# The x1 rows of an encoder layer's mix made on GpSimd instead of VectorE, with other counts of TensorE fillers

**Profile.** One profiled execution on the slowest core, in us unless ns is written; L12 is line 12 of the kernel. 1 busy time (PEld: TensorE's weight loads), 2 busy tenths in 40 slices (PEclk: granted clock), 3 DMA queues, 4 the chain that ended last, 5 costly groups with the idle time before them and its releaser, 6 DMA issues.

```text
span 1138.8 us, 37082 instructions
## 1 busy us (share of the span) xinstructions
PE 1112.6 (98%) x15204; PEld 802.0 (70%) x15205; DVE 572.4 (50%) x1475; ACT 178.0 (16%) x373; POOL 363.5 (32%) x574
## 2 busy tenths in 40 slices
PE   8999999999999999899999999999999999999998
PEld 7889999998878777666666666666666666666653
DVE  3555355457899999733333333333333333333268
ACT  3331111123122222210000000000000000000234
POOL 0043331001000001044444444444444444444423
PEclk9999999999999999899999999999999999999999
DMA  9964231015522356999999778999979999399996
GB/s 309 331 184 149 78 111 38 19 53 157 178 97 112 110 184 253 406 391 413 411 375 413 318 277 317 413 416 411 413 284 415 408 414 416 120 372 412 377 393 271
DMA packets 105348, 319.41 MB, mean 280 GB/s; under 512 B 14476, under 2 KB 46364, under 8 KB 88903
## 3 DMA queue, kind: packets, MB, share of 16 engines
q1 hardware_dynamic: 91366, 288.08, 65.9%
q0 software_dynamic: 12480, 25.23, 6.1%
q10 hardware_dynamic: 1440, 5.24, 1.1%
HBM read 289.63 MB, written 33.61 MB: 284 GB/s over the span
## 4 chain that ended last, share of the span: by engine, by line
PE 79%; DVE 12%; DMA 2%; issue 2%; SPq 2%; ACT 1%; DVEq 0%; POOL 0%; POOLq 0%; PEldq 0%
PE banks L1967 34%; PE banks L1977 17%; PE banks L1623 4%; PE banks L1625 4%; PE banks L1624 4%; PE banks L1610 2%; PE banks L1612 2%; PE banks L1611 2%; DVE h L1328 2%; PE banks L2028 2%; PE banks L2029 2%; PE banks L1606 1%; DVE h L1331 1%; DMA sh2b<-mod_rows 1%; PE banks L1670 1%
## 5 line engine op out<-in xcount | busy, mean ns | idle before, releaser
L1967 PE MATMUL banks<-gu,xT 128*32 128x256 f32 x7168 | 408.1, 379 | 5.6 <-issue 4.1
L1967 PEld LDWEIGHTS banks<-gu,xT 128*32 128x32 f32 x7168 | 242.2, 110 | 152.4 <-issue 9.3
L1977 PE MATMUL banks<-dn,aT 128*32 128x256 f32 x3584 | 214.6, 379 | 1.4 <-DVE aT L1510 1.4
L1977 PEld LDWEIGHTS banks<-dn,aT 128*32 128x32 f32 x3584 | 121.7, 110 | 73.3 <-DVE aT L1510 1.8
L1502 DVE STREAM_TRANSPOSE xT<-xg 128x256 f32<-128x256 f32 x113 | 50.3, 445 | 240.3 <-PE banks L1967 240.3
L764 POOL DMA_INDIRECT xg<-h_rows,g_idx x116 | 128.0, 1103 | 120.8 <-POOL g_idx L761 96.4
L776 POOL DMA_INDIRECT y_rows<-y_sb,s_idx x112 | 114.7, 1024 | 112.8 <-POOL s_idx L772 99.8
L1022 ACT ACTIVATE act_s<-banks 128x128 f32<-128x128 f32 x112 | 31.1, 278 | 551.1 <-PE banks L1967 551.1
L1623 PE MATMUL banks<-hT_h,win_h 128*128 128x256 f32 x384 | 110.0, 286 | 2.0 <-ACT z2T L888 1.1
L1624 PE MATMUL banks<-hT_l,win_h 128*128 128x256 f32 x384 | 107.2, 279 | 0.0
L1625 PE MATMUL banks<-hT_h,win_l 128*128 128x256 f32 x384 | 107.2, 279 | 0.0
(11 more groups left out here) (287 smaller groups left out, 1310.2 us busy)
## 6 DMA issues: line engine op xcount, KB each, us to landing
gu<-in_w_gate_up SPq DMA_DIRECT2D x128, 1024.0 KB, 13.8
dn<-in_w_down SPq DMA_DIRECT2D x64, 1024.0 KB, 16.9
y<-y_rows SPq DMA_DIRECT2D x24, 512.0 KB, 12.7
ada_raw<-in_w_ada SPq DMA_DIRECT2D x20, 512.0 KB, 8.0
ada_raw<-in_w_ada SPq DMA_DIRECT2D x10, 1024.0 KB, 6.0
win_raw<-in_w_in SPq DMA_DIRECT2D x8, 768.0 KB, 8.9
h_rows<-h SPq DMA_DIRECT2D x12, 512.0 KB, 2.6
fin<-x_rows SPq DMA_DIRECT2D x12, 512.0 KB
```

What stands on the lines that cost most here:

```text
L1967: last = mm(ps[2][g * RB:(g + 1) * RB, 0:2 * HQ], xT[:, k * RB:(k + 1) * RB], cols[:, g], start=k == 0, stop=k == KD - 1)
L1977: last = mm(ps[3][g * RB:(g + 1) * RB, 0:DQ], aT[:, k * RB:(k + 1) * RB], dn[s][:, k, g * DQ:(g + 1) * DQ], start=k == 0, stop=k == KE - 1)
```

**Timings so far.**

| | before |
|---|---|
| median of 3 runs | 1141.16 us (1141.03 to 1141.36) |
| the profiled execution: its time | 1140.59 us |
| its span | 1138.8 us |
| TensorE matmul busy | 1112.6 us (98%) |
| VectorE busy | 572.4 us (50%) |
| ScalarE busy | 178.0 us (16%) |
| GpSimd busy | 363.5 us (32%) |
| granted TensorE clock, mean | 0.994 |
| chain that ended last | TensorE 79%, VectorE 12%, DMA 2%, others 7% |

**Reference program.**

```python
def encoder_layer(x, c, ...):
    mod = (jax.nn.silu(c) @ w_ada + b_ada).reshape(bsz, 1, N_MOD, d)
    sh1, sc1, g1, sh2, sc2, g2 = (mod[:, :, i] for i in range(N_MOD))
    h = x * (1 + sc1) + sh1
    mix = token_mixer(h, ...)                       # ends in [A|B] @ w_out
    x = layer_norm(ALPHA * x + g1 * mix, ln1_g, ln1_b)      # these are the x1 rows
    h = x * (1 + sc2) + sh2                                 # the rows called h2
    y = hierarchical_moe(h, ...)   # top-1 of 4 groups, top-2 of 8 experts in it, 32 SwiGLU experts
    return layer_norm(ALPHA * x + g2 * y, ln2_g, ln2_b)
```

**Change tried.** GpSimd makes the x1 rows of all 12 tiles, in three steps (add the shift and multiply by 1/std; multiply by ln_g; add ln_b), in place in `res`, where VectorE did it in two. It starts a tile's steps when its h2 rows are made. The small tiles `mv` and `rstd` are doubled. VectorE's two passes are gone, those of the last tile too, which it made late in the tail. The fillers in the tail are 2 for 8, 22 for 16 and 6 for 4 at three places.

```diff
-        mv = r.take("mv", [P, 2])
-        rstd = r.take("rstd", [P, 1])
+        mv = r.take("mv", [P, 2, 2])
+        rstd = r.take("rstd", [P, 2])
...
             def rstd_of(t):
                 pool.wait_ge(S["var_ready"], t + 1)
-                nc.gpsimd.tensor_tensor(rstd[:], mv[:, 1:2], half_neg[:], ALU.pow).then_inc(S["rstd_ready"], 1)
+                nc.gpsimd.tensor_tensor(rstd[:, t % 2:t % 2 + 1], mv[:, t % 2, 1:2], half_neg[:], ALU.pow).then_inc(S["rstd_ready"], 1)
+
+            def x1_out(t):
+                pool.wait_ge(S["h2_ready"], t + 1)
+                pool.wait_ge(S["rstd_ready"], t + 1)
+                st.done(nc.gpsimd.tensor_scalar(res[t % 2], res[t % 2], mv[:, t % 2, 0:1], rstd[:, t % 2:t % 2 + 1], ALU.add, ALU.mult))
+                st.sync()
+                st.done(nc.gpsimd.tensor_tensor(res[t % 2], res[t % 2], ln_g2, ALU.mult))
+                st.sync()
+                nc.gpsimd.tensor_tensor(res[t % 2], res[t % 2], ln_b2, ALU.add).then_inc(S["x1_ready"], 1)
 
             for t in range(NT):
                 rstd_of(t)
-
-            pool.wait_ge(S["mix_made"], NT)
-            st.done(pool.memset(xg[:], 0.0))
+                if t == NT - 1:
+                    pool.wait_ge(S["mix_made"], NT)
+                    st.done(pool.memset(xg[:], 0.0))
+                x1_out(t)
             pool.wait_ge(S["h2_stored"], 16 * NT)
...
-            def x1_out(t):
-                st.done(nv.scalar_tensor_tensor(res[t % 2], res[t % 2], mv[:, 0:1], ln_g2, ALU.add, ALU.mult))
-                st.sync()
-                nv.scalar_tensor_tensor(res[t % 2], res[t % 2], rstd[:, 0:1], ln_b2, ALU.mult, ALU.add).then_inc(S["x1_ready"], 1)
...
                 h2_out(t, q)
-                if t < NT - 1:
-                    x1_out(t)
...
-            x1_out(NT - 1)
             dve.sem_inc(S["y_ready"], 1)
             turn_x(0, 0, 1)
...
             g2_part(0, KD)
-            warm(1, 8)
+            warm(1, 2)
             h2_transposes(NT - 1)
             warm(1, 4)
             rank(4)
             route(NT - 1)
-            warm(1, 16)
+            warm(1, 22)
             rank(5)
-            warm(1, 4)
+            warm(1, 6)
             pick(4)
```

More of the change, by code:

```diff
@@ L958, in square @@
                 act.wait_ge(S["shift_ready"], t + 1)
-                nc.scalar.activation(squares1, res[t % 2], ACT.Square, bias=mv[:, 0:1], accum_out=stat[:, 1:2]).then_inc(S["res_normed"], 1)
+                nc.scalar.activation(squares1, res[t % 2], ACT.Square, bias=mv[:, t % 2, 0:1], accum_out=stat[:, 1:2]).then_inc(S["res_normed"], 1)
             def copy_h2T(t):
@@ L1317, in second @@
                 dve.wait_ge(S["res_ready"], t + 1)
-                nv.tensor_scalar(mv[:, 0:1], stat[:, 0:1], -1.0 / D, None, ALU.mult).then_inc(S["shift_ready"], 1)
+                nv.tensor_scalar(mv[:, t % 2, 0:1], stat[:, 0:1], -1.0 / D, None, ALU.mult).then_inc(S["shift_ready"], 1)
             def h2_out(t, q):
                 dve.wait_ge(S["res_normed"], t + 1)
-                nv.tensor_scalar(mv[:, 1:2], stat[:, 1:2], 1.0 / D, EPS, ALU.mult, ALU.add).then_inc(S["var_ready"], 1)
+                nv.tensor_scalar(mv[:, t % 2, 1:2], stat[:, 1:2], 1.0 / D, EPS, ALU.mult, ALU.add).then_inc(S["var_ready"], 1)
                 dve.wait_ge(S["shift_ready"], t + 1)
@@ L1327, in h2_out @@
                 for g in range(NQ):
-                    st.done(nv.scalar_tensor_tensor(spread(h2, g), quarter(res[t % 2], g), mv[:, 0:1], quarter(sc2b[q], g), ALU.add, ALU.mult))
+                    st.done(nv.scalar_tensor_tensor(spread(h2, g), quarter(res[t % 2], g), mv[:, t % 2, 0:1], quarter(sc2b[q], g), ALU.add, ALU.mult))
                 dve.wait_ge(S["rstd_ready"], t + 1)
                 st.sync()
-                nv.scalar_tensor_tensor(halves(h2), halves(h2), rstd[:, 0:1], sh2b[q], ALU.mult, ALU.add).then_inc(S["h2_ready"], 1)
-            def x1_out(t):
-                st.done(nv.scalar_tensor_tensor(res[t % 2], res[t % 2], mv[:, 0:1], ln_g2, ALU.add, ALU.mult))
-                st.sync()
-                nv.scalar_tensor_tensor(res[t % 2], res[t % 2], rstd[:, 0:1], ln_b2, ALU.mult, ALU.add).then_inc(S["x1_ready"], 1)
+                nv.scalar_tensor_tensor(halves(h2), halves(h2), rstd[:, t % 2:t % 2 + 1], sh2b[q], ALU.mult, ALU.add).then_inc(S["h2_ready"], 1)
             def logits_out(t):
```

**Forecast.** VectorE set the mix's pace with TensorE close behind, becoming the limit after the change; 4 us there, 1.4 us from transposes and 1 us from clock summed to 6 us, 1135. Predicted 1136 us, range 1130 to 1158.

**Effect.** Run time went up by 2.6%.

| | before | changed |
|---|---|---|
| median | 1141.1 us (1139.71 to 1141.36, 4 runs) | 1170.26 us (1169.72 to 1172.93, 4 runs) |
| ratio, 95% interval | | 1.0259 [1.0247, 1.0272] |
| span of the profiled execution | 1138.8 us | 1169.1 us |
| VectorE busy | 572.4 us | 598.2 us |
| GpSimd busy | 363.5 us | 439.7 us |

What follows compares the result with a forecast made beforehand.

Steps and rivals of the forecast that it cites:

- three steps fit in a tile's 14.3 us: GpSimd's x1 work per tile: price bounded below by its 0.95 us memset of the same shape, so the steps fit.
- the forecast's sum: Whole kernel: 4 us from the mix, 1.4 us from earlier transposes, 1 us from TensorE's clock; 6 us, giving 1135.
- TensorE was to become the limit: Mix: with VectorE relieved, the stage gives back only TensorE's idle 2.4 us and lost clock 1.5 us, 4 us.
- The rival that the prediction named: Mix: GpSimd's steps hold VectorE instructions reading two SBUF tensors, 2.2 us worse per tile, 24 us; slower had chance 0.38.
- total of 1160: Whole kernel under GpSimd holding VectorE: 24 us lost over eleven tiles, with the fillers about 1160.
- the fillers' 2.4: Tail: cutting eight fillers to two returns 1.4 us; fuller fillers from 462 to 484 return 1 us of clock.
- TensorE stands close behind VectorE: Second layer norm to mix end: VectorE busy 138.3 of 146.0 us and setting the pace, TensorE 143.6.
- relief of 28 us: Mix: two passes per tile leave VectorE, 2.56 us each tile, 28 us over eleven tiles.
- 4 were forecast: Mix: gain limited to TensorE's idle 2.4 us plus lost clock 1.5 us, 4 us.

**Why the prediction was wrong.**

**Main cause.** GpSimd's x1 steps hold VectorE. With them the mix ended 24.8 us later and the routing tail took 5.0 us more, together the 30 us of span that the change costs. With GpSimd busy as long on memsets of the same rows, which read nothing from SBUF, the kernel took 1134.2 us instead of 1170.3 (1141.8 before on its chip), the tail up to the second expert block 43.1 us instead of 48.8 (43.9 before), and VectorE's passes on two SBUF tiles were back at their old length, but for one that waits behind a held tensor-scalar pass. So neither the moved work nor its lateness makes the loss, nor do the fillers: with the old counts the changed kernel took 1170.9 us.

Most of the hold comes with the steps' reading, but not all of it. Over the mix VectorE's remaining passes grew by 51.5 us beside the steps and still by 13.0 us beside the memsets, there in tensor-scalar passes and copies. The memsets are also shorter, 0.95 us against up to 2.4. For the passes on two SBUF tiles that does not matter, since a memset beside them did not lengthen them at all (0.29 us, as before); for the tensor-scalar passes length and reading were not tried apart.

**The step that failed** is that GpSimd's "three steps fit in a tile's 14.3 us". They do: they take 1.2 + 2.4 + 2.4 = 6.0 us. But fitting was taken to mean free: the forecast's sum has nothing for what the steps do to VectorE, and so TensorE was to become the limit. VectorE stayed the limit, busy 31.9 of 33.4 us in a pair of tiles. While the steps run, a VectorE pass on four elements per partition took 2.36 us instead of 0.15, ending 0.02 us after the GpSimd step. VectorE set the pace of this stage before the change (138.3 us busy of 146.0, with TensorE's few waits on it), so each held microsecond lengthens the tile. Per tile VectorE saved 2.56 us and was held 4.7 us.

**The rival that the prediction named, GpSimd's steps holding VectorE, was the outcome; it was priced nearly right, in part by luck, but given too little weight.** It put the hold at an estimated 4.75 us per tile, from one memset of 0.95 us and twice that for the two-input steps; the busy times give 4.7. Two errors met there: the steps take 6.0 us, and VectorE is held for about four fifths of that. The rival also had only passes on two SBUF tiles, while a tensor-scalar pass on one makes 1.84 of the 4.9 us of the odd tile. Eleven tiles of 2.1 to 2.2 us net are 23 to 24 us, and the mix ended 24.8 us later. Its total of 1160 does not follow from its terms: 1141 and 24, less the fillers' 2.4, are 1163. Beyond that it was short by the tail, which it left out: the last tile's x1 steps now meet the expert choice of the tail, where three passes are held for 4.6 us (for example 2.38 us for 0.23), TensorE stands idle for 4.5 us and its granted clock falls to 0.50, the 1.2 GHz level, for some 8 us. The range was also inconsistent with the text: its top, 1158, lay below the rival's own 1160.

**A row could have raised the rival's chance.** What VectorE runs right after the h2 rows are the routing passes, many of them with two SBUF inputs, and that is just when GpSimd's steps are released. The Trainium skill (SBUF — State Buffer, "Who interferes with whom") says which kinds contend: VectorE with two SBUF inputs against a GpSimd instruction that reads SBUF, plain copies and tensor-scalar passes in their 2-port mode against any GpSimd instruction, and reductions never. The traces agree on all three: 1.18 us for 0.29 beside a reading step and 0.29 beside a memset for a product of two tiles; 0.93 for 0.17 beside a memset for a tensor-scalar pass; 0.29 in every case for the reduction.

**What was right.** That TensorE stands close behind VectorE, so that relief of 28 us would give back only a few: with GpSimd on memsets VectorE was busy 15 us less in the mix (the 28 less 13 of hold), TensorE was busy 146.0 of the 146.0 us from 288 to 434 at full clock, and the mix ended 5.2 us earlier, where 4 were forecast. That kernel has the new fillers too, and its 1134.2 us are near the 1135 that the forecast's sum gave. Of the fillers' 2.4 us nothing is settled: alone in the kernel before they gave a ratio of 0.9991 [0.9977, 1.0005], and the old counts in the changed kernel left it at 1170.9 us.

**What to carry to other kernels.**

Before moving elementwise work from VectorE to GpSimd, list what VectorE will run beside it: passes on two SBUF tiles, and plain copies and tensor-scalar passes, can stand still for the whole length of a GpSimd step, however small they are (2.36 us for 0.15 on four elements per partition; four copies of 256 columns took 5.26 us for 1.12). So the price of the move is up to the length of GpSimd's steps on VectorE's own clock, to be compared with what VectorE saves: here 4.7 against 2.56 us per tile. It pays where VectorE is held for less than it saves, as it was with the memsets (1.2 us per tile). And work taken off the engine that sets the pace is worth no more than the distance to the next engine: with the memsets VectorE was busy 15 us less in the mix, which ended 5 us earlier.

**What the runs showed that was not expected.**

A GpSimd memset, which reads nothing, also holds VectorE, but only some passes: a tensor-scalar pass on four elements per partition took 0.93 us beside memsets (0.17 alone), with a median of 0.926 over its six executions, and four such passes on 384 elements took 3.85 us together (1.64 alone), while two-tile passes kept their length unless they were queued behind a held one. A tensor-scalar pass that began 0.09 us before the end of a memset kept its 0.17 us.

The hold works both ways. While VectorE works on the mix's second tile, its large passes meet GpSimd's steps for the first tile, and both get longer; in the changed kernel's timelines:

```profile
306.73 3.24 POOL L749 TENSOR_TENSOR w_col<-w_col,ln_g 128x1024 f32<-128x1024 f32 x1
```

```profile
306.50 1.23 DVE L1326 SCALAR_TENSOR_TENSOR res<-xr,res 128x1024 f32<-128x1024 f32 x1
...
307.84 3.23 DVE L1266 TENSOR_TENSOR z_l<-z2T,z_h 128x1024 fp32r<-128x1024 f32 x1
```

The times fit engines that take turns, the one that began first going first. A VectorE pass on two SBUF tiles had begun 0.23 us before GpSimd's step and kept its length, 1.23 us; the step took 3.24 us (2.39 in the steady tiles). VectorE's next pass, 1.22 us elsewhere, began during the step and took 3.23 us: it ended at 311.07, 1.10 us after the step did. So the length of a record includes its wait, and a sum of such lengths counts some time on both engines.

The 128x1 power on GpSimd, 0.83 us beside VectorE's h2 passes, holds nothing that the trace shows: in the kernel before such a power begins 0.1 us after the first of the four passes, and each of them takes 0.65 to 0.71 us. Why this one does not hold them was not tried.
